# Seven block products for eight in the down projection of the third block's MLP

**Profile.** One profiled execution on the slowest core, in us unless ns is written; L12 is line 12 of the kernel. 1 busy time (PEld: TensorE's weight loads), 2 busy tenths in 40 slices (PEclk: granted clock), 3 DMA queues, 4 the chain that ended last, 5 costly groups with the idle time before them and its releaser, 6 DMA issues.

```text
span 2772.3 us, 37404 instructions
## 1 busy us (share of the span) xinstructions
PE 2734.1 (99%) x14030; PEld 2357.1 (85%) x14030; DVE 1579.7 (57%) x2371; ACT 1056.7 (38%) x1717; POOL 1132.0 (41%) x557
## 2 busy tenths in 40 slices
PE   7999999999999999999999999999999999999999
PEld 5887788888777788887999999999998877888887
DVE  7757577865465589996424516645563577432111
ACT  4334533334465533334223413121333348433222
POOL 3542654445522644445322423332335233344443
PEclk9999999999999999999999999999999999999999
DMA  7450255552521255553111123333332131123232
GB/s 278 161 201 23 92 187 192 197 174 93 179 69 53 89 193 187 197 172 101 59 61 61 54 84 121 123 121 137 122 114 76 61 103 59 64 97 99 91 99 91
DMA packets 91992, 328.32 MB, mean 118 GB/s; under 512 B 10308, under 2 KB 11076, under 8 KB 91720
## 3 DMA queue, kind: packets, MB, share of 16 engines
q1 hardware_dynamic: 87552, 312.21, 33.2%
q10 hardware_dynamic: 4296, 14.17, 1.6%
HBM read 322.67 MB, written 2.10 MB: 117 GB/s over the span
## 4 chain that ended last, share of the span: by engine, by line
PE 60%; DVE 2%; POOL 1%; issue 1%; ACT 0%; DVEq 0%; ACTq 0%
PE pair L1776 28%; PE pair L1778 19%; PE bank L1778 4%; PE pair L1588 1%; PE bank L1621 1%; PE pair L1604 1%; PE bank L1588 1%; PE pair L1956 1%; PE bank L1706 1%; PE bank L1561 0%; PE pair L1561 0%; PE bank L1541 0%; DVE UF L2576 0%; DVE ADA L2100 0%; DVE pair L2099 0%
## 5 line engine op out<-in xcount | busy, mean ns | idle before, releaser
L629 POOL TENSOR_TENSOR WL<-RAW,WH 128x1024 fp32r<-128x1024 f32 x388 | 975.2, 2514 | 1452.5 <-ACT WH L907 732.9
L982 ACT ACTIVATE WH<-RAW 128x1024 fp32r<-128x1024 f32 x212 | 223.2, 1053 | 370.4 <-PE pair L1776 162.1
L2284 DVE SCALAR_TENSOR_TENSOR XT<-pair,GATE,XT 128x512 f32 (+1 forms) x116 | 87.0, 750 | 335.7 <-PE pair L1778 190.9
L2103 DVE CUSTOM_DVE_ANT_0 ADA<-ADA,CB 128x1024 f32<-128x1024 f32 x112 | 209.2, 1870 | 110.3 <-DMA ADA<-in_ast 107.6
L907 ACT ACTIVATE WH<-RAW 128x1024 fp32r<-128x1024 f32 x176 | 185.3, 1054 | 130.2 <-DMA RAW<-in_wst 64.3
L1776 PE MATMUL pair<-Uh,WH 128*128 128x384 f32 x832 | 214.7, 338 | 0.0
L1776 PE MATMUL pair<-Uh,WL 128*128 128x384 f32 x832 | 211.1, 334 | 0.0
L1776 PE MATMUL pair<-Ul,WH 128*128 128x384 f32 x832 | 211.1, 334 | 0.0
L1778 PE MATMUL pair<-Hh,WH 128*128 128x512 f32 x432 | 168.5, 390 | 2.2 <-DVE Hl L750 2.2
L1778 PE MATMUL pair<-Hl,WH 128*128 128x512 f32 x432 | 168.1, 389 | 0.0
L1778 PE MATMUL pair<-Hh,WL 128*128 128x512 f32 x432 | 168.1, 389 | 0.0
(11 more groups left out here) (488 smaller groups left out, 6264.3 us busy)
## 6 DMA issues: line engine op xcount, KB each, us to landing
RAW<-in_wst SPq DMA_DIRECT2D x390, 512.0 KB, 3.5
ADA<-in_ast SPq DMA_DIRECT2D x192, 512.0 KB, 4.6
NB<-in_nbias ACTq DMA_DIRECT2D x8, 768.0 KB, 4.4
XT<-in_xt SPq DMA_DIRECT2D x8, 256.0 KB, 13.1
STRIP<-in_strip ACTq DMA_DIRECT2D x8, 256.0 KB, 2.6
CB<-in_cb ACTq DMA_DIRECT2D x4, 512.0 KB, 4.2
out_xt<-XT SPq DMA_DIRECT2D x8, 256.0 KB, 2.0
VN<-VN ACTq DMA_DIRECT2D x4, 384.0 KB, 4.5
```

What stands on the lines that cost most here:

```text
L629: pool.tensor_tensor(WL[:, s4], RAW[:, s2], WH[:, s4].bitcast(F32), ALU.subtract)\
L982: act.activation(WH[:, c % 4], RAW[:, c % 2], ACT.Copy).then_inc(S("hi_done"), 1)
L2103: dve.tensor_tensor_reduce(tile, tile, cb[:, 0], 1.0, 0.0, ALU.mult, ALU.add, AD[:, u, 0:1])\
L2284: ins = dve.scalar_tensor_tensor(out=flat(XT[:, ds(jl, 1)]), in0=bank[:], scalar=gate_of(jl), in1=flat(XT[:, ds(jl, 1)]), op0=ALU.mult, op ...
```

**Timings so far.**

- time, median of 3: 2773.38 us (2773.23 to 2775.41)
- span of the profiled execution: 2772.3 us
- TensorE (PE) busy: 2734.1 us, 99%, 14030 matmuls
- VectorE (DVE) busy: 1579.7 us, 57%
- ScalarE (ACT) busy: 1056.7 us, 38%
- GpSimd (POOL) busy: 1132.0 us, 41%
- granted TensorE clock: 0.9 of full speed or more in all 40 slices
- DMA: 328.32 MB, mean 118 GB/s

**Reference program.**

```python
def _mlp(h, w1, w2):            # w1 [1024, 4096], w2 [4096, 1024]
    return jnp.square(jax.nn.relu(h @ w1)) @ w2

x = x + gx2 * _mlp(_modulate(_rms(x, norm_mlp_g[i]), sx2, cx2), mlp_w1[i], mlp_w2[i])
if not last:
    ctx = ctx + gc2 * _mlp(_modulate(_rms(ctx, norm_mlp_g[i]), sc2, cc2), mlp_w1[i], mlp_w2[i])
...
# beside it, for the next block i + 1:
sx1, cx1, gx1, sx2, cx2, gx2 = jnp.split((cond_x @ ada_w[i] + ada_b[i])[:, None, :], N_MOD, axis=-1)
sc1, cc1, gc1, sc2, cc2, gc2 = jnp.split((cond_c @ ada_w[i] + ada_b[i])[:, None, :], N_MOD, axis=-1)
```

**Patch.** The down projection of the third block's MLP is no longer done in 32 plain jobs. For 28 of the 32 hidden tiles it is done in 28 pairs (seven groups of four): a pair is a 2 x 2 block of weights (two blocks of 256 hidden channels by 128 outputs) against a 2 x 2 block of the hidden tiles (by the two halves of the tokens), computed with seven products of blocks (P1 to P7) instead of eight. Each product is 2 tiles deep and has three matmuls of 384 columns per tile, 42 matmuls in a pair. GpSimd forms four sums of weight blocks for each pair, VectorE four differences of hidden blocks for each two hidden tiles. Partial products are read out of the running PSUM bank between products and added to the residual each time. The last four hidden tiles are done by eight plain jobs that are four tiles deep. Up jobs are interleaved: eight, then four after each group, two after the sixth and two after the last. The fourth block's modulation is a product on VectorE and an accumulating copy on ScalarE, in the up jobs alone. `WHU` and `WLU` hold two pairs and lie where `WH` and `WL` lie.

```diff
+S_GROUPS = 7
+def seven_product_jobs():
+    found = [("up", t) for t in range(8)]
+    for g in range(S_GROUPS):
+        found += [("down", 4 * g + d) for d in range(4)]
+        found += [("up", t) for t in ((28, 29), (30, 31))[g - 5] if g >= 5] if g >= 5 else [("up", 8 + 4 * g + u) for u in range(4)]
+    return found
+S_JOBS = seven_product_jobs()
+S_UP = {t: n for n, (kind, t) in enumerate(S_JOBS) if kind == "up"}
+S_DOWN = {q: n for n, (kind, q) in enumerate(S_JOBS) if kind == "down"}
+S_ORDER = [("P1", 0), ("P7", 0), ("P6", 0), ("P2", 0), ("P4", 0), ("P5", 0)]
+for _d in range(1, 4):
+    S_ORDER += [("P1", _d), ("P7", _d), ("P3", _d - 1), ("P6", _d), ("P2", _d), ("P4", _d), ("P5", _d)]
+S_ORDER.append(("P3", 3))
+S_PRODUCTS = {"P1": (0, 0, 0), "P7": (3, 5, 2), "P6": (4, 4, 0), "P2": (1, 1, 1), "P4": (2, 6, 2), "P5": (5, 3, 0), "P3": (6, 2, 0)}
+S_TARGETS = {"P1": (0, 0), "P7": (1, 1), "P6": (1, 0), "P2": (0, 0), "P4": (1, 0), "P5": (1, 1), "P3": (0, 1)}
+S_OPENS = ("P1", "P7", "P2")
+S_CLOSES = ("P3", "P4", "P2")
...
+S_ADA = {}
+for _t, _n in zip(range(3, 32), (1, 1, 1, 2, 2) + (1,) * 9 + (2, 2, 3, 2, 2, 2, 3) + (2,) * 8):
+    S_ADA[_t] = tuple(range(144 + sum(map(len, S_ADA.values())), 144 + sum(map(len, S_ADA.values())) + _n))
...
-    def mlp(layer, u_fill, h_fill, ctx, ada=None):
+    def mlp(layer, u_fill, h_fill, ctx):
         for g in range(MLP_GROUPS):
-            up_ada, down_ada = (ada + 16 * (g - 1), ada + 16 * (g - 1) + 8) if ada and g else (None, None)
-            add("mlp_up", KT, layer, "u", u_fill, ctx=ctx, ada=up_ada, group=g)
-            add("down", KT, layer, "h", h_fill, ctx=ctx, ada=down_ada, group=g, last=g == 3, gate=5)
+            add("mlp_up", KT, layer, "u", u_fill, ctx=ctx, group=g)
+            add("down", KT, layer, "h", h_fill, ctx=ctx, group=g, last=g == 3, gate=5)
             h_fill += KT
         return h_fill
-    h = mlp(2, 40, h, True, ada=144)
+    add("s_mlp", len(S_JOBS), 2, "u", 40, ctx=True, gate=5)
+    adas.append(NADA)
+    add("down", KT, 2, "h", h, nk=4, ctx=True, group=S_GROUPS, last=True, gate=5)
+    h += 4
...
+            def s_mlp_pool():
+                pool_steps = Steps(pool, S("pool_step"))
+                def weight_sums(q):
+                    g, d = divmod(q, 4)
+                    j, s = down_job(q), SS4[q % 2]
+                    raw_landed(pool, j)
+                    if d == 1:
+                        pool.wait_ge(S("s_comb_lo"), again("s_comb_lo", 2 * g + 2))
+                    if q >= 2:
+                        pool.wait_ge(S("lo_done"), down_job(q - 2) + 1)
+                    a11, a12, a22, a21 = (RAW[:, j % 2, 2 * b:2 * b + 2] for b in range(4))
+                    at = pool_steps.mark(pool.tensor_tensor(s[:, 2], a22, a21, ALU.add))
+                    pool.tensor_tensor(s[:, 0], a11, a21, ALU.subtract)
+                    pool.wait_ge(S("pool_step"), at)
+                    pool_steps.link(pool.tensor_tensor(s[:, 1], s[:, 2], a11, ALU.subtract))
+                    pool.tensor_tensor(s[:, 3], a12, s[:, 1], ALU.subtract).then_inc(S("s_weights"), 1)
+                def pair_low(q):
+                    j, slot = down_job(q), pair_slot(q)
+                    weight_sums(q)
+                    pool.wait_ge(S("s_raw_hi"), again("s_raw_hi", q + 1))
+                    pool.tensor_tensor(WLU[:, slot, 0:3], RAW[:, j % 2, 0:6].rearrange("p (a b) n -> p a b n", b=2),
+                                       WHU[:, slot, 0:3].bitcast(F32), ALU.subtract).then_inc(S("s_raw_lo"), 1)
+                    pool.wait_ge(S("hi_done"), j + 1)
+                    pool.tensor_tensor(WLU[:, slot, 3:7], SS4[q % 2][:], WHU[:, slot, 3:7].bitcast(F32), ALU.subtract)\
+                        .then_inc(S("lo_done"), 1)
+                def combined_low(g, i):
+                    pool.wait_ge(S("s_comb_hi"), again("s_comb_hi", 2 * g + i + 1))
+                    pool.tensor_tensor(HCl[:, 3:7, i], TT4[:], HCh[:, 3:7, i].bitcast(F32), ALU.subtract).then_inc(S("s_comb_lo"), 1)
+                def up_low(t):
+                    lo(up_job(t), t % 4, up_job(t) % 2)
+                for kind, n in S_JOBS:
+                    if kind == "down":
+                        if n % 4 < 3:
+                            pair_low(n + 1)
+                        elif n == 27:
+                            up_low(30)
+                            up_low(31)
+                        else:
+                            for u in range(2):
+                                up_low(4 * (n // 4) + 8 + u)
+                        continue
+                    g, u = n // 4 - 1, n % 4
+                    if n < 4:
+                        up_low(n + 4)
+                    elif n == 28:
+                        combined_low(g, 0)
+                        combined_low(g, 1)
+                        pair_low(4 * g)
+                    elif n < 28:
+                        if u < 2 and n >= 8:
+                            up_low(n + 2)
+                        if u < 2:
+                            combined_low(g, u)
+                        if u == 2:
+                            pair_low(4 * g)
...
+            def s_mlp_act():
+                def up_hi(t):
+                    j = up_job(t)
+                    if t < 8:
+                        act.wait_ge(S("pe_job"), j - 3)
+                    elif t >= 30:
+                        act.wait_ge(S("pe_job"), down_job(26) + 1)
+                    else:
+                        act.wait_ge(S("pe_job"), down_job(4 * (t // 4 - 2) + 2 + t % 4 // 2) + 1)
+                    raw_landed(act, j)
+                    act.activation(WH[:, t % 4], RAW[:, j % 2], ACT.Copy).then_inc(S("hi_done"), 1)
+                def pair_hi(q):
+                    g, d = divmod(q, 4)
+                    j, slot = down_job(q), pair_slot(q)
+                    if d >= 2:
+                        act.wait_ge(S("pe_job"), j - 1)
+                    elif g == 6:
+                        act.wait_ge(S("pe_job"), (up_job(29) if d else down_job(23)) + 1)
+                    else:
+                        act.wait_ge(S("pe_job"), up_job(4 * g + 5 + 2 * d) + 1)
+                    raw_landed(act, j)
+                    act.activation(WHU[:, slot, 0:3], RAW[:, j % 2, 0:6].rearrange("p (a b) n -> p a b n", b=2), ACT.Copy)\
+                        .then_inc(S("s_raw_hi"), 1)
+                    act.wait_ge(S("s_weights"), again("s_weights", q + 1))
+                    act.activation(WHU[:, slot, 3:7], SS4[q % 2][:], ACT.Copy).then_inc(S("hi_done"), 1)
+                def combined_hi(g, i):
+                    if g and i == 0:
+                        act.wait_ge(S("pe_job"), down_job(4 * g - 1) + 1)
+                    hidden_ready(act, 4 * g + 2 * i)
+                    act.activation(HCh[:, 0, i], HF[:, 2 * i, 0:HALF_TC], ACT.Copy)
+                    hidden_ready(act, 4 * g + 2 * i + 1)
+                    act.activation(HCh[:, 1:3, i], HF[:, 2 * i + 1].rearrange("p (h n) -> p h n", h=2), ACT.Copy)\
+                        .then_inc(S("s_tile_hi"), 1)
+                    act.wait_ge(S("s_comb"), again("s_comb", 2 * g + i + 1))
+                    act.activation(HCh[:, 3:7, i], TT4[:], ACT.Copy).then_inc(S("s_comb_hi"), 1)
+                def plain_hi(t):
+                    hidden_ready(act, t)
+                    act.activation(Hh[:, t - 28], HF[:, t % 4], ACT.Copy).then_inc(S("s_plain_hi"), 1)
+                def last_hi(u):
+                    j = S_END + u
+                    act.wait_ge(S("pe_job"), (down_job(27) if u < 2 else up_job(30)) + 1)
+                    raw_landed(act, j)
+                    act.activation(WH[:, u], RAW[:, j % 2], ACT.Copy).then_inc(S("hi_done"), 1)
+                def load_ada(m):
+                    if m >= 146:
+                        act.wait_ge(S("ada_done"), m - 1)
+                    act.dma_start(ADA[:, m % 2], a["ast"][m]).then_inc(S(f"ada_land{m % 2}"), 16)
+                def ada_added(m):
+                    if m % 4 == 0:
+                        act.wait_ge(S("ada_evac"), m // 4)
+                    act.wait_ge(S("ada_mul"), again("ada_mul", m - 143))
+                    if ada_width(m) == 2:
+                        act.activation(AJ[:], AJ[:], ACT.Copy, accum_out=AD[:, m % 4, 1:2])
+                    act.activation(ADA[:, m % 2], ADA[:, m % 2], ACT.Copy, accum_out=AD[:, m % 4, 0:1]).then_inc(S("ada_done"), 1)
+                    if m + 2 < NADA:
+                        load_ada(m + 2)
+                def relu(t):
+                    g, u = divmod(t, 4)
+                    if t < 2:
+                        act.wait_ge(S("bank_read"), S_J0 + 2)
+                    else:
+                        act.wait_ge(S("pe_job"), up_job(t) + 1)
+                    if g:
+                        act.wait_ge(S("s_tile_lo"), again("s_tile_lo", 2 * (g - 1) + u // 2 + 1))
```

(230 more changed lines are left out.)

79 lines of the change are left out of this document (73 added, 6 removed).

**Forecast.** TensorE, busy without a gap at full clock in the third block's MLP, was taken as the bound. Terms -29 + 9 + 8 + 7 + 2 = -3, taken as -7 for overlap, gave 2766 us, range 2747 to 2788.

**Effect.** Run time went up by 4.0%.

The changed kernel took 2886.32 us (median of 4, 2881.6 to 2888.63) against 2774.07 us for the kernel before (4 runs): 1.0402 times as long, 95% interval 1.0388 to 1.0417. It is 112 us slower, where 2766 us had been forecast.

What follows compares the result with a forecast made beforehand.

Steps and rivals of the forecast that it cites:

- the modulation, set at 2 us: Fourth block's modulation in the up jobs: splitting takes long passes off VectorE, but three in one up job delay its relu; 2 us.
- The gain: Third block's down projection on TensorE: 168 fewer 384-column matmuls at 0.173 us each, worth 29 us.
- weights that come late in third and fourth pairs: Rounding waits for a released slot, then ScalarE and GpSimd need 5.9 us against TensorE's 5.2: 9 us in 14 pairs.
- 8 us for the first read of a group: At group starts VectorE finishes the last hidden tile before reading the first product, delaying the third: 1.1 us in seven groups.
- the last group's short lead: Only two up tiles cover the last group's sums, tile splits and first pair's weights: about 7 us uncovered.
- overlap: The bounds on the waits partly overlap, since one wait gives the others time: sum of -3 taken as -7 us.
- the forecast's strongest way to be slower: GpSimd's small passes cost a fixed part each, setting 8.5 us a pair: 1 us more in 28 pairs, about 2790 us.

**Why the prediction was wrong.**

**The main cause.** The changed kernel took 112 us more, where a gain of 7 had been forecast, because the fourth block's modulation was packed into the up jobs alone, as a chain over two engines that takes longer from one hidden tile to the next than TensorE takes for an up job (15.9 and 10.6 us in one group, against 8.3). With the pair scheme whole and the modulation's arithmetic cut to 16 of 1024 columns the kernel took 2777.3 us, 109 us less than the 2886.3 us with it. The gaps that the chain makes also drop TensorE's clock.

**The step that failed: the modulation, set at 2 us, cost 109 us.** The forecast said that splitting the modulation takes long passes off VectorE, and that three steps in one up job only delay its relu. The split takes next to nothing off VectorE: a bare product of 1024 columns took 2245 ns in the changed kernel and the fused pass 2364 ns in the same place, and VectorE's busy time fell by 14 us only. Both have two operands in SBUF, and both take 1.22 us when GpSimd idles and up to 4.5 us when they begin inside a GpSimd pass. What the split did add is a hand-over and a copy on ScalarE of 1.05 us, with a second one where the context needs it, all ahead of the relu. With fused passes in the same places the kernel took 2830.5 us, so the split cost 56 us; with the products kept and ScalarE's copies cut to 16 columns it took 2835.3 us, so 51 us hang on the copies' length in the chain.

**The forecast counted single passes and not the period of the chain.** One hidden tile, then the next step's products on VectorE, then ScalarE's sums, the relu and the next hidden tile follow one another. In one group of the changed kernel's trace three hidden tiles stood 15.9 and 10.6 us apart (they began at 1676.52, 1692.39 and 1702.98 us), where TensorE needs 8.3 us for an up job. Once the period is longer than the job, TensorE runs out of free banks and has to stop. Of the 15.9 us some 5.5 are the pairs' own differences and splits on VectorE. In the 10.6 us the two products take 6.1 us beside GpSimd, where 2.4 us would do alone. By these rows the period would then be about 7 us and fit (an estimate): so VectorE and GpSimd holding each other up is a part of the cause. No run took that away alone.

**Place more than amount.** Before, fused passes took VectorE 137.6 us in this MLP, one step to a job, and TensorE did not wait for them; in the changed kernel the products took 131.0 us. So the modulation did not grow; it was crowded together, beside the pairs' own passes, with which VectorE's busy time went from 1579.7 to 1716.9 us. With fused passes in place of the split the remaining cost over next to no arithmetic was 53 us. The same fused passes one step at a time over up jobs and pairs, with the relu ahead of the loads on ScalarE, brought 2806.3 us, so 24 us of it went with the piling up and that order. The other 29 us stand, by the trace, with VectorE passes between the reads of a pair, which hold up GpSimd's splits (3.35 us instead of 2.40) and are held up by them. This last share was read from the trace and not isolated in a run, and there the amount of VectorE's work is not ruled out.

**The order is not enough.** With the relu and the hidden tile ahead of the modulation in each up job the kernel took 2876.2 us. The waits for hidden tiles fell by 30 us, and the waits for the first read of a group grew by 35 us. The next relu still waited on ScalarE for the sums of the job before, so the chain kept all its links.

**The gain was right in count and price.** The forecast took 168 matmuls of 384 columns off TensorE at 0.173 us each, 29.1 us. The trace has 168 fewer, and at full clock those of a pair start 0.173 us apart in the median, as the plain ones do. With that taken as the gain, the growth of the span, 107.5 us, is 94.2 us more idle time of TensorE and 42.4 us of busy time above full pace, less 29.1 us.

**The pairs' own waits came out near their sum, in part by luck.** The forecast set 9 us for weights that come late in third and fourth pairs, 8 us for the first read of a group and 7 us for the last group's short lead, 24 us in all, and took 4 back for overlap. With next to no modulation arithmetic TensorE idled 19.7 us more than before: 9.1 us at the first read and 6.3 us ahead of the last group, both near their terms. Late weights cost no wait of a microsecond in third or fourth pairs, where 9 us had been set. Waits that had no term stood in their place, 2.9 us at the end of the stage for the last residual the longest. The span lay 4.5 us over that of before, so on top of the idle time came 13.9 us of busy time above full pace, for which the forecast had no term. So the pairs alone are no gain: 2777.3 us against 2774.3.

**GpSimd's sums, the forecast's strongest way to be slower, are not the cause.** The forecast feared that small passes cost a fixed part each and make GpSimd need 8.5 us for a pair, which sends the kernel to about 2790 us (another 28 us; on its own 2766 that is 2794). Without the sums the kernel took 2882.5 us, within the spread of the changed kernel. With next to no modulation arithmetic a sum took 0.74 us and all of GpSimd's passes for a pair 7.2 us, where TensorE needs 7.3; in the changed kernel they took 7.8 us, but TensorE's waits were elsewhere.

**The clock was left out.** The forecast charged a gap with its own length. After a gap of 4.99 us the granted clock was 0.57 in the next 6.5 us and two matmuls took 0.64 us instead of 0.35, until it rose. By the clock records and TensorE's busy time under them, an estimate of what the lower clock cost is 35.8 us, on top of 94.2 us of gaps; the other 6.6 us of the 42.4 are hand-overs, which next to no modulation arithmetic leaves nearly as they are (7.2 us).

**What to carry to other kernels.**

Work that is "off the critical path" is placed by its engine's queue, not by its name: before moving it, add up the chain from one tile to the next over all engines that it passes, with the lengths that passes have beside the other engines' work, and compare that period with the time of the job that is to hide it. Here splitting a fused pass in two shortened nothing on the first engine, and it added a hand-over. Here the gaps on a full TensorE cost some four tenths of their length more (35.8 us on 94.2), in slower matmuls behind them.

**What the runs showed of the hardware.**

VectorE passes with two operands in SBUF and GpSimd passes held each other up: products that take 1.22 us alone took up to 4.54 us when they began inside a GpSimd pass, and a GpSimd pass over 1536 columns took 4.31 us in the mean beside modulation and 3.51 us with next to none of its arithmetic. Reads of PSUM into the residual, which have one operand in SBUF, kept to 608 to 619 ns for 384 columns in all 112 passes. Two 384-column matmuls took 0.64 us at the lower clock and 0.35 us at the higher.
